# Moving ScalarE's gelu table load behind the next period's copies and norm, and reordering TensorE's waits, in a fused decoder-layer kernel

## The chip, the cores and the metric

One Trainium2 chip. The program runs on 8 cores at once. A core has TensorE (PE, matrix products and transposes), VectorE (DVE), ScalarE (ACT), GpSimd (POOL) and SyncE (SP), each with its own queue that is worked off strictly in order. The metric is device microseconds of the slowest core. In the trace a matmul shows as two records, the load of its weights (PEld) and the pass itself (PE).

## The reference, cut to what matters

One layer over 4 prompts of 4096 rows and 128 samples of 8 rows, width 1024. The mixer computes, for every tile of 128 rows:

```
h = LN0(x)*(1+scale1)+shift1 ;  [q|k|v|zu|zv] = h @ w_in        (1024 -> 512+128+128+512+512)
A = gelu(zu) * (tril(W_s) @ LN(gelu(zv)) + b_s)                  per 128-row chunk, 8 heads
B = softmax over [scores in a 128-wide sliding window, sink] @ v   8 query heads, 2 key heads, partial rotary
x = LN1(alpha*x + gate1 * concat(A, B) @ w_o)
```

and the feed-forward part computes `x = LN2(alpha*x + gate2 * ((silu(h@w_gate) * (h@w_up)) @ w_down))`. The modulation vectors come from `silu(c) @ w_ada + b_ada`.

## The kernel before

Each core has 16 prompt tiles, one halo tile (position 0, keys and values alone) and one tile of samples (position 9, `SMP`). The program has two stages. In the **mixer stage** a loop over periods p = 1 to 18 (`NPOS` = 18) runs on every engine; it is a software pipeline written out by hand: period p projects tile p, finishes the attention and gating of tile p-1, multiplies tile p-1 by w_o, closes tile p-2 (residual and LN1) and transposes the normed input of tile p+1. The **feed-forward stage** then runs over groups of three tiles. Nothing in that stage is touched, except that its first two products stand inside period 18.

All order comes from the position of instructions in an engine's queue and from semaphores. Each `wait_ge` is an instruction of its own in the queue.

TensorE in period p, in order, with the lines of the trace: project_qkv (L762, 8 matmuls of 512 columns and 8 of 256; it ends with `s_zq`), values of tile p-1 (L865, 16 matmuls of 65 columns), gating of tile p-1 (L899, the bias as one matmul of 64 rows by 512 columns, then L901, 8 matmuls), project_v (L762), transpose_qk (L801, 5 transposes, waits for the rotation on VectorE, `s_rot`), in periods 4, 5, 6, 11, 12, 13 a slice of the modulation (`ADA_IN`: L742 or L732), in 7 and 8 the cached keys (`KEYS_IN`: L809), in 14, 16 and 17 a transpose of an FFN input (L944, `PREP`), project_u (L762), the first half of transpose_x of p+1 (L756, waits for gelu of zv, `s_gl`), transpose_mix (L916), the second half of transpose_x (L756, waits for gelu of zu, `s_gu`), scores (L851 and masks L819), project_out of tile p-1 (L929). Period 9 waits, besides, for the samples' modulated input from GpSimd (L624, `s_xp`). Period 10 has values_samples and then transpose_values (L887), which waits for a copy on ScalarE (L1181).

ScalarE in period p: copy_qkv (L1149 copies q and k out of PSUM, L1155 v; ends with `s_vf`), norm_x of p+1 (L1100), in 14, 16, 17 norm_h2 (L1123), norm_close of tile p-2 (L1235, waits for GpSimd's terms L561), gelu_v (L1190), copy_qk_t (L1173), in 7 and 8 a copy of cached keys (L1177), gelu_u (L1197), copy_mix_t (L1208), evac_x (L1115), norm_gv (L1201), the load of exp's table (L1141), exps (L1217, four), the load of gelu's table (L1141). In period 10 the order behind norm_x is gelu_v, the copy L1181, copy_qk_t, norm_close. `table(func, n)` at L1141 is a 1-element activation ahead of which the table is loaded.

VectorE in period p: close_half of tile p-2 twice (L1483, L1487, L1496; L1499 ends it), rotate_qk (L1417 to L1426, waits for `s_vf`), attended (L1448 to L1459), gate_stats (L1315), in 14, 16, 17 evac_h2 (L1402, 8 operations), its half of evac_x (L1347), statistics of tile p+2.

GpSimd in period p: weight loads of that period, terms_close (L553, L555, L561), x1_gain (L593, waits for norm_close), terms_gv, x1_bias (L598), in period 8 modulate_input (L620, L624), gate_values (L605, L609), terms_x of p+2, in 13, 15, 16 terms_h2.

Of the kernel before, what the change touches and what calls it, by code (L numbers as in the profile page):

```python
# [26 lines left out]
NPOS = 18  # L27
# [65 lines left out]
ADA_NO = {}  # L93
# [23 lines left out]
def build_nc():  # L117
# [23 lines left out]
    bsr = din("bsr", [64, 256])  # L141
    hind = din("hind", [64, 512])
    masks = din("masks", [128, 4, 2, 128])
# [14 lines left out]
    with es:  # L158
# [39 lines left out]
        lnv = sb("lnv", [128, 2, D], F32)  # L198
        bsx = sb("bsx", [64, 2, 128], BF16)
        cos_sb = sb("cos_sb", [128, 18, 8], F32)  # L200
# [100 lines left out]
        xinb.append(RR.take(D))  # L301
        ind = RR.take(512, BF16)[0:64, :]
        RRf = RR.t[:].bitcast(F32)
# [21 lines left out]
        def sem(name):  # L325
# [36 lines left out]
                                                            sem("s_mTp"), sem("s_mT"), sem("s_wo"))  # L362
        s_txr, s_mv, s_rs, s_pn, s_x1 = sem("s_txr"), sem("s_mv"), sem("s_rs"), sem("s_pn"), sem("s_x1")

# [355 lines left out]
        def pe_program(e):  # L720
# [25 lines left out]
            def transpose_x(p, half):  # L746
                if half == 0:
                    e.wait_ge(s_xn, p + 1)
                    if p > 1:
                        e.wait_ge(s_gl, p - 1)  # L750
                        if p - 1 in ADA_IN:
                            e.wait_ge(s_ada, ADA_NO[ADA_IN[p - 1][-1]])
                elif p > 1:
                    e.wait_ge(s_gu, p - 1)
                for c in range(4 * half, 4 * half + 4):
                    ins = e.transpose(out=tb(p, c), in_=xn[:, c * 128:(c + 1) * 128], identity=ident[:])  # L756
                if half:
                    ins.then_inc(s_xT, 1)
# [6 lines left out]
            def project_qkv(p):  # L765
                e.wait_ge(s_xa, xa_count(p))
                e.wait_ge(s_xd, p + 1)
                if p == SMP:
                    e.wait_ge(s_xp, 1)
                if p:  # L770
                    project(0, 512, bank(0))
                else:
                    e.wait_ge(d_win[0], 16)
# [13 lines left out]
            def project_u(p):  # L787
                e.wait_ge(s_rot, p + 1)
                if p == 1:
                    e.wait_ge(d_win[2], 16)  # L790
                project(768, 512, bank(0)).then_inc(s_zu, 1)

            def transpose_qk(p):

                e.wait_ge(s_rot, p + 1)
                if p > 2:
                    e.wait_ge(s_txr, p - 2)
                elif p:
                    e.wait_ge(s_kT, p)
                for j in (4,) if p == 0 else (4, 0, 1, 2, 3):  # L800
                    ins = e.transpose(out=bankbf(6)[:, j * 128:(j + 1) * 128], in_=qkb[:, j * 128:(j + 1) * 128], identity=ident[:])  # L801
# [22 lines left out]
            def scores(p):  # L824

                e.wait_ge(s_kT, p + 1)
                if p > 1:
                    e.wait_ge(s_tsg, p - 1)
                else:
                    e.wait_ge(d_mask, 32)  # L830
                if p - 1 in PREP:
                    e.wait_ge(s_h2d, PREP[p - 1] + 1)
                t = tile_of(p)
                if p == SMP:
# [70 lines left out]
            def transpose_mix(p):  # L905
                e.wait_ge(s_tsg, p)
                if 1 < p < NPOS - 1:
                    e.wait_ge(s_txr, p - 1)
                if p + 1 in ADA_IN:
# [3 lines left out]
                if p + 1 in KEYS_IN:  # L913
                    e.wait_ge(s_kTc, KEYS_IN[p + 1] + 1)
                for c in range(8):
                    ins = e.transpose(out=bankbf(mix_bank(p))[:, c * 128:(c + 1) * 128], in_=mixcat[:, c * 128:(c + 1) * 128], identity=ident[:])  # L916
                ins.then_inc(s_mTp, 1)

            def project_out(p):
                e.wait_ge(s_mT, p)  # L920
                if p + 1 < NPOS:
                    e.wait_ge(s_kT, p + 2)
                else:
                    e.wait_ge(s_txr, p - 1)
                if p == 1:
                    e.wait_ge(d_wo, 16)
                for half in range(2):
                    for k in range(8):
# [94 lines left out]
            for p in range(1, NPOS + 1):  # L1023
# [18 lines left out]
                if early:  # L1042
                    if p - 1 != SMP:
                        project_v(p)
                    transpose_qk(p)
                    for c in ADA_IN.get(p, ()):
                        if c // 2 in (2, 5):
# [45 lines left out]
        def act_program(e):  # L1093
# [168 lines left out]
            for p in range(1, NPOS + 1):  # L1262
# [3 lines left out]
                if p + 1 < NPOS:  # L1266
                    norm_x(p + 1)
                if p - 1 in PREP:
                    norm_h2(PREP[p - 1])
# [23 lines left out]
                if early:  # L1293
                    exps(p)
                    table(AF.Gelu_apprx_tanh if p + 1 < NPOS else AF.Silu, 0)

# [12 lines left out]
        def dve_program(e):  # L1309
# [165 lines left out]
            def close_half(p, half):  # L1475
# [15 lines left out]
                else:  # L1491
                    own.done(ins)
                    own.settle()
                    if p > 1:
# [105 lines left out]
            ada(0)  # L1600

            e.wait_ge(d_bsr, 16)
            own.done(e.tensor_copy(out=bsx[:], in_=bsf))
            own.settle()
# [123 lines left out]
def _prep(x_prompt, x_sample, cache_k_win, cache_v_win, c_prompt, c_sample,  # L1728
# [16 lines left out]
    for r in (0, 32):  # L1745
        bsr[r:r + 8, 0:128] = b_s0
        bsr[r:r + 8, 128:256] = np.tile(b_s0[:, :8], (1, 16))
    hind = np.zeros((64, 512), f32)
    for h in range(8):
# [65 lines left out]
```

## Time and profile before

| | |
|---|---|
| median of 3 runs, slowest core | 854.45 us (854.21 to 854.78) |
| the profiled execution's own time | 858.05 us |
| its span on the slowest core (6) | 856.5 us |
| spans of the 8 cores | 846.5 to 856.5 us |
| busy: PE, DVE, ACT, POOL | 779.3, 429.0, 334.2, 259.1 us |
| mean granted TensorE clock, core 6 | 0.978 |
| table loads of ScalarE at L1141 | 36 of 1283 ns |
| first feed-forward matmul (L964) on core 6 | 346.8 us after the start |

Busy time is summed over instructions of an engine; "idle before" in a row is the time for which an engine had nothing running ahead of a group, with what released it. The periods of the mixer stage take some 14 to 20 us each; period 3 starts near 88 us and period 17 ends near 346 us, both counted from the start of the span of core 6.

### The profile page before, as it was taken

How to read it: one execution, taken by the hardware profiler on the slowest of the kernel's cores; microseconds unless marked ns; L12 is line 12 of the kernel's file. 1: busy time of each engine (PE TensorE's matmuls, PEld its weight loads, DVE VectorE, ACT ScalarE, POOL GpSimd, SP SyncE). 2: the span in 40 equal slices, each digit the busy share in tenths (PEclk: the TensorE clock that was granted, in tenths of full speed). 3: DMA queues.
4: the chain of work that ended last, by engine and by line, in shares of the span. 5: the costliest groups of instructions: out<-in, count | busy, mean ns of one | idle time of the engine just before them, and what ended most of it. 6: DMA issues, size and time to landing. Idle time of an engine off the chain costs nothing.

```text
span 856.5 us, 15491 instructions; the slowest of 8 cores (846.5 to 856.5 us)
## 1 busy us (share of the span) xinstructions
PE 779.3 (91%) x5219; PEld 437.6 (51%) x5219; DVE 429.0 (50%) x907; ACT 334.2 (39%) x582; POOL 259.1 (30%) x353
## 2 busy tenths in 40 slices
PE   2747789989999888989999999999999999999995
PEld 0323345554555454555556654665466546654872
DVE  5224277777667677524374426532753175316416
ACT  2236369898778878423103300340034103310210
POOL 5122168778676757530010001100100010001001
PEclk9999999999899899999999999999999999999998
DMA  9999969981349991899342003200230023001201
GB/s 147 163 172 187 152 105 184 194 177 56 113 105 190 198 187 69 166 221 189 66 147 75 1 1 128 95 2 1 102 121 2 1 80 117 1 1 74 75 2 49
DMA packets 49365, 88.03 MB, mean 103 GB/s; under 512 B 8804, under 2 KB 31460, under 8 KB 49256
## 3 DMA queue, kind: packets, MB, share of 16 engines
q0 software_dynamic: 34944, 37.62, 31.5%
q1 hardware_dynamic: 14344, 49.42, 17.4%
q8 instruction: 43, 0.70, 0.3%
q14 instruction: 34, 0.28, 0.1%
HBM read 106.30 MB, written 20.32 MB: 148 GB/s over the span
## 4 chain that ended last, share of the span: by engine, by line
PE 64%; DMA 8%; POOL 8%; issue 8%; DVE 6%; ACT 4%; another core or an unknown queue 1%; DVEq 0%; POOLq 0%; ACTq 0%; SPq 0%
PE ps L991 18%; PE ps L968 17%; PE ps L964 17%; DMA W<-w_in 5%; PE ps L762 4%; PE ps L929 2%; PE ps L732 2%; POOL RX L593 1%; DMA RX<-xs 1%; POOL rstd L555 1%; POOL RX L598 1%; DMA RX<-xp 1%; ACT RX L1235 1%; DMA x1d<-RX 1%
## 5 line engine op out<-in xcount | busy, mean ns | idle before, releaser
L1230 ACT ACTIVATE sg<-ps 128x384 f32<-128x384 f32 (+1 forms) x132 | 62.2, 472 | 328.9 <-PE ps L964 328.9
L1508 DVE TENSOR_TENSOR RH<-sg,ps 128x384 bf16<-128x384 f32 (+1 forms) x132 | 70.0, 531 | 173.7 <-PE ps L968 130.7
L991 PE MATMUL ps<-W,RH 128*128 128x512 bf16 x704 | 152.9, 379 | 0.0
L762 PE MATMUL ps<-W,RH 128*128 128x512 bf16 (+1 forms) x552 | 121.6, 372 | 13.5 <-DMA W<-w_in 9.1
L991 PEld LDWEIGHTS ps<-W,RH 128*128 128x128 bf16 x704 | 68.8, 98 | 82.4
L553 POOL TENSOR_SCALAR rsP<-mvP 128x1 f32<-128x1 f32 x17 | 14.7, 862 | 291.7 <-DVE mvP L1317 285.3
L968 PE MATMUL ps<-RH,RX 128*128 128x384 bf16 (+1 forms) x528 | 93.0, 320 | 0.0
L964 PE MATMUL ps<-RH,RX 128*128 128x384 bf16 (+1 forms) x528 | 92.5, 319 | 0.5 <-DVE RH L1508 0.5
L968 PE MATMUL ps<-RH,WA 128*128 128x384 bf16 (+1 forms) x528 | 91.9, 317 | 0.0
L964 PE MATMUL ps<-RH,WA 128*128 128x384 bf16 (+1 forms) x528 | 91.9, 317 | 0.0
L762 PEld LDWEIGHTS ps<-W,RH 128*128 128x128 bf16 x552 | 54.3, 102 | 66.9 <-issue 24.7
L553 POOL TENSOR_SCALAR rstd<-mv 128x1 f32<-128x1 f32 x52 | 11.6, 222 | 210.7 <-DVE mv L1317 174.6
L968 PEld LDWEIGHTS ps<-RH,RX 128*128 128x128 bf16 x528 | 52.1, 99 | 30.3 <-issue 1.3
L968 PEld LDWEIGHTS ps<-RH,WA 128*128 128x128 bf16 x528 | 51.7, 98 | 29.4
L964 PEld LDWEIGHTS ps<-RH,WA 128*128 128x128 bf16 x528 | 51.3, 98 | 29.5
L964 PEld LDWEIGHTS ps<-RH,RX 128*128 128x128 bf16 x528 | 51.3, 98 | 29.1 <-issue 1.1
L929 PE MATMUL ps<-W,RH 128*128 128x512 bf16 x272 | 63.1, 386 | 1.8 <-DMA W<-w_o 1.3
L1515 DVE TENSOR_TENSOR ps<-ps,gate 128x1024 f32<-128x1024 f32 x15 | 18.5, 1233 | 68.1 <-PE ps L991 68.1
L593 POOL TENSOR_TENSOR RX<-RX,lnv 128x1024 f32<-128x1024 f32 x17 | 40.0, 2356 | 27.9 <-ACT RX L1235 27.9
L1141 ACT ACT_TABLE_LOAD x36 | 46.2, 1283 | 1.9 <-DVE dmy L1568 1.3
L929 PEld LDWEIGHTS ps<-W,RH 128*128 128x128 bf16 x272 | 25.8, 99 | 34.9 <-issue 7.6
L598 POOL TENSOR_TENSOR RX<-RX,lnv 128x1024 f32<-128x1024 f32 x17 | 40.1, 2357 | 0.3
(173 smaller groups left out, 985.7 us busy)
## 6 DMA issues: line engine op xcount, KB each, us to landing
RR<-x1d SPq DMA_DIRECT2D x24, 512.0 KB, 3.3
RX<-w_ada POOLq DMA_DIRECT2D x11, 1024.0 KB, 24.7
x1d<-RX SPq DMA_DIRECT2D x17, 512.0 KB, 6.8
yp<-RR SPq DMA_DIRECT2D x15, 512.0 KB, 2.6
RX<-xp SPq DMA_DIRECT2D x12, 512.0 KB, 6.9
xa<-x1d SPq DMA_DIRECT2D x10, 512.0 KB, 5.1
W<-w_down POOLq DMA_DIRECT2D x2, 2048.0 KB, 28.0
WA<-w_gate POOLq DMA_DIRECT2D x1, 2816.0 KB, 28.2
```

Source lines behind the costliest of these rows:

```text
L553: own.done(e.tensor_scalar(out=rstd_[:], in0=mv_[:, 1:2], scalar1=EPS, scalar2=None, op0=ALU.add))
L593: own.done(e.tensor_tensor(out=x1s[m % 2], in0=x1s[m % 2], in1=lnv[:, 0, :], op=ALU.mult))
L598: e.tensor_tensor(out=x1s[m % 2], in0=x1s[m % 2], in1=lnv[:, 1, :], op=ALU.add).then_inc(s_x1, 1)
L762: ins = e.matmul(out=out[:, 0:w], lhsT=hT[:, k, :], rhs=w_in_sb[:, k, c0:c0 + w], start=(k == 0), stop=(k == 7))
L929: ins = e.matmul(out=bank(6 + half), lhsT=mixcatT[:, k, :], rhs=w_o_sb[:, k, half * 512:(half + 1) * 512], start=(k == 0), stop=(k == 7))
L964: ins = e.matmul(out=bank(ba)[:, 0:N], lhsT=wg[:, k, fl * 128:(fl + 1) * 128], rhs=h2T[g % 2][:, k, 0:N], start=(k == 0), stop=(k == 7))
L968: ins = e.matmul(out=bank(ba + 1)[:, 0:N], lhsT=wu[:, k, fl * 128:(fl + 1) * 128], rhs=h2T[g % 2][:, k, 0:N], start=(k == 0), stop=(k == 7))
L991: ins = e.matmul(out=bank(b + half), lhsT=hidT[:, f, t * 128:(t + 1) * 128], rhs=wd_sb[:, f, half * 512:(half + 1) * 512], start=(f == 0), ...
L1141: own.done(e.activation(out=dmy[:, n:n + 1], in_=dmy[:, 2 + n:3 + n], func=func))
L1230: e.activation(out=sg[:, (f % 2) * 384:(f % 2) * 384 + N], in_=bank(2 * (f % 2))[:, 0:N], func=AF.Silu).then_inc(s_si, 1)
L1508: e.tensor_tensor(out=hidT[:, f, 0:N], in0=sg[:, (f % 2) * 384:(f % 2) * 384 + N], in1=bank(2 * (f % 2) + 1)[:, 0:N], op=ALU.mult).then_in ...
L1515: own.done(e.tensor_tensor(out=f_, in0=f_, in1=(gate_s if q == SQ else gate2)[:], op=ALU.mult))
```

## The change

Six edits. In every period from 2 to 17 ScalarE loads gelu's table behind copy_qkv and norm_x, instead of behind the exponentials of the period before; the number of loads stays. TensorE's waits are put in another order, and three that others imply are dropped. transpose_qk waits for the first half of the close alone (`s_b6`), and the modulation slices and cached keys, which use bank 7, wait for the whole (`s_txr`). On VectorE a new semaphore stands where the own one stood. The bias matmul of gating gets 128 rows instead of 64, the lower 64 being zero (`bsx`, `ind`). One memset at the start fills them.

```diff
 def transpose_x(p, half):
     if half == 0:
+        if p - 1 in ADA_IN:
+            e.wait_ge(s_ada, ADA_NO[ADA_IN[p - 1][-1]])
         e.wait_ge(s_xn, p + 1)
         if p > 1:
             e.wait_ge(s_gl, p - 1)
-            if p - 1 in ADA_IN:
-                e.wait_ge(s_ada, ADA_NO[ADA_IN[p - 1][-1]])
 def project_qkv(p):
-    e.wait_ge(s_xa, xa_count(p))
-    e.wait_ge(s_xd, p + 1)
     if p == SMP:
         e.wait_ge(s_xp, 1)
+    e.wait_ge(s_xd, p + 1)
+    e.wait_ge(s_xa, xa_count(p))
 def project_u(p):
-    e.wait_ge(s_rot, p + 1)
 def transpose_qk(p):
-    e.wait_ge(s_rot, p + 1)
     if p > 2:
-        e.wait_ge(s_txr, p - 2)
+        e.wait_ge(s_b6, p - 2)
     elif p:
         e.wait_ge(s_kT, p)
+    e.wait_ge(s_rot, p + 1)
 def scores(p):
-    e.wait_ge(s_kT, p + 1)
-    if p > 1:
-        e.wait_ge(s_tsg, p - 1)
-    else:
+    if p == 1:
         e.wait_ge(d_mask, 32)
     if p - 1 in PREP:
         e.wait_ge(s_h2d, PREP[p - 1] + 1)
+    e.wait_ge(s_kT, p + 1)
 def transpose_mix(p):
-    e.wait_ge(s_tsg, p)
-    if 1 < p < NPOS - 1:
-        e.wait_ge(s_txr, p - 1)
     if p + 1 in ADA_IN:
...
     if p + 1 in KEYS_IN:
         e.wait_ge(s_kTc, KEYS_IN[p + 1] + 1)
+    if 1 < p < NPOS - 1:
+        e.wait_ge(s_txr, p - 1)
+    e.wait_ge(s_tsg, p)
 def project_out(p):
-    e.wait_ge(s_mT, p)
-    if p + 1 < NPOS:
-        e.wait_ge(s_kT, p + 2)
-    else:
-        e.wait_ge(s_txr, p - 1)
     if p == 1:
         e.wait_ge(d_wo, 16)
+    if p + 1 == NPOS:
+        e.wait_ge(s_txr, p - 1)
+    e.wait_ge(s_mT, p)
 # TensorE, period p, behind transpose_qk(p)
+    if p in ADA_IN or p in KEYS_IN:
+        e.wait_ge(s_txr, p - 2)
 # ScalarE, period p
     if p + 1 < NPOS:
         norm_x(p + 1)
+    if 1 < p < NPOS:
+        table(AF.Gelu_apprx_tanh, 0)
...
     if early:
         exps(p)
-        table(AF.Gelu_apprx_tanh if p + 1 < NPOS else AF.Silu, 0)
+    if p + 1 == NPOS:
+        table(AF.Silu, 0)
 # VectorE, close_half, first half
-    own.done(ins)
-    own.settle()
+    ins.then_inc(s_b6, 1)
+    e.wait_ge(s_b6, p)
 # VectorE, start, and the tiles of the bias
-bsx = sb("bsx", [64, 2, 128], BF16)
+bsx = sb("bsx", [128, 2, 128], BF16)
-ind = RR.take(512, BF16)[0:64, :]
+ind = RR.take(512, BF16)
+own.done(e.memset(bsx[64:128, :, :], 0.0))
-own.done(e.tensor_copy(out=bsx[:], in_=bsf))
+own.done(e.tensor_copy(out=bsx[0:64, :, :], in_=bsf))
```

## Rows read from the trace of the kernel before

**Rows 1.** Waits of TensorE: total us, times, longest us.
```profile
PE ps L801 <- DVE RH L1426: 11.5, 11, 3.1
PE ps L851 <- DVE RH L1402: 3.3, 2, 1.7
PE ps L762 <- POOL RH L624: 1.5, 1, 1.5
PE ps L887 <- ACT WA L1181: 1.0, 1, 1.0
```
**Rows 2.** Timeline of ScalarE around period 11: start us, us, what [idle before].
```profile
229.84 2.04 ACT L1217 ACTIVATE RH<-ps 128x512 bf16<-128x512 f32 x4
231.90 1.28 ACT L1141 ACT_TABLE_LOAD   x1
...
233.31 0.67 ACT L1149 CAST RH<-ps 128x640 bf16<-128x640 f32 x1
...
234.04 1.25 ACT L1100 ACTIVATE RH<-RX,nmr,rstd 128x1024 bf16<-128x1024 f32 x1
235.25 1.24 ACT L1235 ACTIVATE RX<-RX,nmr,rstd 128x1024 f32<-128x1024 f32 x1
```
**Rows 3.** Timeline of TensorE, period 11.
```profile
230.02 2.76 PE L762 MATMUL ps<-W,RH 128*128 128x512 bf16 x16
232.62 0.65 PE L865 MATMUL ps<-vext,RH 128*128 128x65 bf16 x16
233.20 0.39 PE L899 MATMUL ps<-RR,bsx 64*128 64x512 bf16 x1
233.52 0.41 PE L901 MATMUL ps<-RH,RR 128*128 128x64 bf16 x8
233.76 1.89 PE L762 MATMUL ps<-W,RH 128*128 128x512 bf16 x8
235.83 0.44 PE L801 MATMUL ps<-ident,RH 128*128 128x128 bf16 x5 [0.18 <-issue]
```
**Rows 4.** Timeline of VectorE, last operation of the rotation in period 11.
```profile
235.34 0.23 DVE L1426 TENSOR_TENSOR RH<-RH 128x80 bf16<-128x80 f32 x1
```
**Rows 5.** Timeline of ScalarE, copy_qkv in period 15.
```profile
302.05 0.69 ACT L1149 CAST RH<-ps 128x640 bf16<-128x640 f32 x1 [3.63 <-PE ps L762]
```
**Rows 6.** Timeline of ScalarE, gelu_u in period 9.
```profile
205.15 0.62 ACT L1197 ACTIVATE RH<-ps 128x512 f32<-128x512 f32 x1
```
**Rows 7.** Timeline of TensorE, second half of transpose_x in period 9.
```profile
205.91 0.38 PE L756 MATMUL ps<-ident,RH 128*128 128x128 bf16 x4 [0.34 <-ACT RH L1197]
```
**Rows 8.** Timeline of GpSimd, x1_gain in periods 4 and 5.
```profile
128.73 2.36 POOL L593 TENSOR_TENSOR RX<-RX,lnv 128x1024 f32<-128x1024 f32 x1 [1.55 <-ACT RX L1235]
...
143.43 2.35 POOL L593 TENSOR_TENSOR RX<-RX,lnv 128x1024 f32<-128x1024 f32 x1 [1.54 <-ACT RX L1235]
```
**Rows 9.** Timeline of ScalarE, norm_close in periods 8 and 9.
```profile
186.35 1.24 ACT L1235 ACTIVATE RX<-RX,nmr,rstd 128x1024 f32<-128x1024 f32 x1 [0.55 <-POOL nmr L561]
...
202.47 1.24 ACT L1235 ACTIVATE RX<-RX,nmr,rstd 128x1024 f32<-128x1024 f32 x1 [0.22 <-POOL nmr L561]
```
**Rows 10.** Timeline of ScalarE, norm_x and the samples' copy in period 10.
```profile
216.60 1.24 ACT L1100 ACTIVATE RH<-RR,nmr,rstd 128x1024 bf16<-128x1024 f32 x1 [2.02 <-POOL nmr L561]
...
218.22 0.99 ACT L1181 COPY WA<-ps 65x1024 f32<-65x1024 f32 x1
```
**Rows 11.** Timeline of TensorE, project_out in period 14.
```profile
294.13 5.17 PE L929 MATMUL ps<-W,RH 128*128 128x512 bf16 x16
```
**Rows 12.** Timeline of TensorE, transpose_qk in period 16.
```profile
320.49 0.44 PE L801 MATMUL ps<-ident,RH 128*128 128x128 bf16 x5 [2.43 <-DVE RH L1426]
```
**Rows 13.** Timeline of ScalarE, norm_h2 in period 17.
```profile
334.61 1.26 ACT L1123 ACTIVATE xn<-xa,nmr,rstd 128x1024 bf16<-128x1024 f32 x1
```
**Rows 14.** Timeline of TensorE, scores in period 17.
```profile
341.23 0.61 PE L851 MATMUL ps<-RH 64*128 64x512 bf16 x4 [1.59 <-DVE RH L1402]
```
**Rows 15.** Page, the costliest groups: busy us, mean ns, idle before.
```profile
L1141 ACT ACT_TABLE_LOAD x36 | 46.2, 1283 | 1.9 <-DVE dmy L1568 1.3
```

More of the change, by code:

```diff
@@ L141, in build_nc @@
     bsr = din("bsr", [64, 256])
-    hind = din("hind", [64, 512])
+    hind = din("hind", [128, 512])
     masks = din("masks", [128, 4, 2, 128])
@@ L362, in build_nc @@
                                                             sem("s_mTp"), sem("s_mT"), sem("s_wo"))
-        s_txr, s_mv, s_rs, s_pn, s_x1 = sem("s_txr"), sem("s_mv"), sem("s_rs"), sem("s_pn"), sem("s_x1")
+        s_b6, s_txr, s_mv, s_rs, s_pn, s_x1 = sem("s_b6"), sem("s_txr"), sem("s_mv"), sem("s_rs"), sem("s_pn"), sem("s_x1")
         s_gv, s_kTcp, s_kTc, s_ptc, s_pvc, s_oc = sem("s_gv"), sem("s_kTcp"), sem("s_kTc"), sem("s_ptc"), sem("s_pvc"), sem("s_oc")
@@ L1747, in _prep @@
         bsr[r:r + 8, 128:256] = np.tile(b_s0[:, :8], (1, 16))
-    hind = np.zeros((64, 512), f32)
+    hind = np.zeros((128, 512), f32)
     for h in range(8):
```

## The prediction

> **What bounds the kernel now.** I read the waits of TensorE first, then the timelines of ScalarE, TensorE, VectorE and GpSimd period by period. The change only touches the mixer stage, about the first 346 us. TensorE's largest wait there that the change could shorten is for the rotation: 11.5 us in 11 waits [rows 1]. The reader is to see how that wait comes about in an ordinary period, 11. project_qkv ends at 230.02 + 2.76 = 232.78 [rows 3]. ScalarE's exponentials end at 231.88, gelu's table and its one-element activation follow, and copy_qkv starts at 233.31 [rows 2]: the load keeps ScalarE for 233.31 - 231.90 = 1.41 us. The rotation ends at 235.34 + 0.23 = 235.57 [rows 4], 2.26 after the copy starts, and transpose_qk starts at 235.83 [rows 3], 0.26 later. So the load is on TensorE's path. But not with 1.41 us: where ScalarE stood idle for the projection, the copy started at 302.05 [rows 5], 0.15 after project_qkv's last record ended (301.90 by the same timeline). In period 11 a copy without the load ahead of it would start at 232.78 + 0.15 = 232.93, 0.38 earlier, no more; the other 1.03 us of the load lie in time in which ScalarE would have waited for TensorE anyway.
>
> The second thing to see is that some periods are not set by this wait at all. In periods 4 to 7 GpSimd goes round without a pause: from one x1_gain to the next 143.43 - 128.73 = 14.70 us, its only idle time above the 0.2 to 0.5 us between its own operations being the 1.54 us of norm_close on ScalarE [rows 8] (the next two rounds are 14.73 and 14.98). gelu_v stands behind that norm_close, and both halves of transpose_x wait for the gelus. In periods 9 and 10 what ends TensorE's waits is ScalarE's queue.
>
> **The change part by part.** Constants: the load costs 1.41 where it stands. From the copy's start to norm_x 0.73 (234.04 - 233.31), from norm_x to the next instruction 1.16 to 1.21 (235.25 - 234.04) [rows 2]. A single TensorE wait is followed by its transpose 0.14 after the producer's end (205.15 + 0.62 = 205.77, then 205.91 [rows 6, 7]); with a second wait behind it, as now before transpose_qk, 0.26 (above). So each wait put behind the one that blocks costs about 0.11, and each taken from there saves it.
>
> New rule for an ordinary period: copy at project_qkv's end + 0.15, norm_close not before copy + 0.73 + 1.2 + 1.41 = + 3.3; rotation's end at copy + 2.26, transpose_qk 0.14 later, so 2.55 after project_qkv's end, where it is 3.05 now.
>
> Periods 1 to 3: 0. TensorE waits there for weights from DMA and then for the close on VectorE, which end 1 to 3 us after anything that ScalarE does.
>
> Periods 4 to 7: 0. transpose_qk would be 0.2 to 0.8 earlier, and the bias matmul 0.2, but the ring of GpSimd is untouched: norm_close is ready before GpSimd's terms in all four (copy + 3.3 is 0.3 to 0.9 ahead of its present start). If that cover were gone, 2.1 us would be gained here (0.5, 0.3, 0.5 and 0.8).
>
> Periods 7 and 8: transpose_mix now waits last for the copy of the cached keys, which blocks it; the change puts two more waits behind it, 0.2 each time. In 8 norm_close starts at 186.35 on GpSimd's release [rows 9]; by the new rule at 186.84, + 0.49. GpSimd continues from it without a pause to L624, for which TensorE waits 1.5 us at the start of period 9 [rows 1], so the 0.49 come through whole; and the wait for L624 had stood last and now has two behind it, + 0.21. Sum + 0.70.
>
> Period 9: ScalarE had its table during a wait of 2.1 us for TensorE, so the load was free. Now it stands between norm_x and norm_close. norm_close starts 0.22 after ScalarE is ready [rows 9]; the load makes it later by 1.41 less that and less 0.1 in the spacing, + 1.09. gelu_v, gelu_u and the second transpose_x, already waiting for ScalarE [rows 7], follow: + 1.09.
>
> Period 10: norm_x waits 2.02 for GpSimd [rows 10], again free time in which the table had been loaded. The load now follows norm_x and delays gelu_v and the copy at 218.22 [rows 10], for which TensorE waits 1.0 us [rows 1]: + 1.41 in full.
>
> Periods 11, 12, 13: transpose_qk from 3.05, 3.00 and 2.94 to 2.55 behind project_qkv: - 0.50, - 0.43, - 0.37, together - 1.30. For this TensorE must be free. In 11 it is free at 233.76 + 8 x 0.216 = 235.49 [rows 3], that is 2.71 behind; here the wider bias matmul counts. L899 to L901 takes 0.32 for 512 columns against 0.216 in L762, and 16 matmuls of L865 take 0.58 up to L899 where at 0.030 (L901: 0.24 for 8) they would take 0.48 [rows 3]: 0.10 on either side, so 2.51. gelu_v is later by 1.0 in 11, and its release of transpose_x then falls together with TensorE's arrival (both at 238.14); in 12 and 13 a modulation slice of 3.6 us stands in front.
>
> The Trainium skill, "TensorEngine Tiling (Array Packing)", Key Properties, says that a change of tiling mode drains TensorE; the 0.10 on either side of the 64-row matmul agree. By that rule alone, counted in all 17 gatings, it would give 3.3 us, and the periods in which something else ends last take that away again.
>
> Period 14: + 0.11. GpSimd's weight issues hold norm_close, the table hides behind that; scores waits for evac_h2 and then for one more wait.
>
> Period 15: ScalarE waited 3.63 for the projection [rows 5], so the load was free; now gelu_v is 0.9 later and both halves of transpose_x 0.6. But period 16 has TensorE idle for 2.43 on a VectorE chain that starts from a transfer of x [rows 12], with over 1 us to spare: 0 for the two, less 0.12 for the wait order.
>
> Period 17: there is no norm_x. The load stands directly ahead of norm_h2, which moves from 334.61 [rows 13] to 334.38 + 1.41 = 335.79, + 1.18. gelu_v + 1.18, statistics and evac_h2 on VectorE + 0.73 (they had 0.4 of other work there), scores, waiting for evac_h2 [rows 14], + 0.84 with the wait order; the exponentials, through GpSimd's terms of gv, + 1.18, and values of tile 17 + 1.04. The last gating saves 0.20.
>
> Sum: 0.70 + 1.09 + 1.41 - 1.30 + 0.11 - 0.12 + 1.04 - 0.20 = + 2.7 us on the profiled 858.05 us. The memset (a small tile at the start, beside DMA waits) and the new semaphore on VectorE (one wait for another) cost 0. The profiled execution is 3.6 above the median; carried over, 854.45 + 2.7 = 857.2.
>
> Unknown: TensorE's clock. After waits of 1.7 and 1.7 us the 16 matmuls of project_out took 5.17 us [rows 11] where others take 3.6, and the same is seen behind the 2.43 of rows 12. Such a stretch costs 1.6. The change makes waits longer in 9, 10 and 17 and shorter elsewhere; bounds: one such stretch less (- 1.6), two more (+ 3.2); I take 0, nearest to the rows of period 9, where 1.5 us did nothing.
>
> The load has 1283 ns [rows 15] and 1.41 with all that follows. The Trainium skill, "ScalarE: Activation LUTs", What ACT_TABLE_LOAD costs, gives 2.66 us for a switch with a drain; the timeline contradicts it here. With 2.66 the moved loads of 8, 9, 10 and 17 would cost 1.25 each more and the estimate would be about + 7.7.
>
> **The rivals.** (a) **TensorE is the bound everywhere**, the ring of GpSimd and the late gelus give way. For it: it is busy for 779.3 of 856.5 us, with idle times in 4 to 7 of a few tenths. Against: rows 8. Then 2.1 in 4 to 7 and 0.2 for the bias in about 14 further periods (2.8) come off: 2.7 - 4.9 = - 2.2, 852.3. This is the case on the other side; it decides from the point at which GpSimd's round in 4 to 7 becomes shorter than 14.7. (b) **The clock**: longer waits in 9, 10 and 17 bring one or two low stretches: 858.8 to 860.4. (c) **The two signs cancel**: ScalarE's delays in 9 or 17 are half hidden (a gelu arrives when TensorE is late anyway): + 1, 855.4. (d) The change doesn't do what it says: if a copy or norm needed gelu's table, a load would still stand ahead of it; nothing moves but the waits, about 854. The 36 loads [rows 15] for 36 dummy activations speak against. (e) A switch with a 2.66 us drain, 862.
>
> **How the numbers follow.** What can be told from no change is 0.2%, 1.7 us. Chances: forecast 0.36, (b) 0.22, (c) 0.20, (a) 0.15, (d) 0.04, (e) 0.03. Slower takes the forecast, (b), (e) less its lower edge, 0.58; same takes (c), (d) and that edge, 0.25; faster (a) and the luckier part of the clock, 0.17. Range 852.4 to 860.4: from (a) to two low stretches.
>
> **What would show it.** In the changed profile copy_qkv starts 0.15 behind project_qkv and transpose_qk 2.55 behind it in 11 to 13; GpSimd's rounds in 4 to 7 stay at 14.7; TensorE waits over 2 us for L1181 in period 10 and about 1 us for gelu_v in 9; L899 to L901 is 0.22; the first L964 on core 6 starts near 349.5. I am wrong if the rounds of 4 to 7 shorten, or if the waits in 9, 10 and 17 do not grow.

## The result, and the profile after

The changed kernel takes 862.64 us (median of 16 runs, 860.96 to 866.28) against 855.74 us for the kernel before, timed beside it (16 runs). The ratio is 1.0086, 95% interval 1.0072 to 1.0100: about 7 us slower. In some executions the cores of one die run in a second, slower state at a lower granted clock; every ratio and interval here compares executions without it. The forecast was 2.7 us slower and a range up to 860.4; the direction was right, the size was not, and the time lies outside the range.

The page of the changed kernel, slowest core (0): span, then busy time and share of each engine.

```profile
span 860.6 us, 15451 instructions; the slowest of 8 cores (856.5 to 860.6 us)
PE 775.2 (90%) x5219; PEld 435.6 (51%) x5219; DVE 428.4 (50%) x908; ACT 334.4 (39%) x582; POOL 258.7 (30%) x353
L1227 ACT ACTIVATE sg<-ps 128x384 f32<-128x384 f32 (+1 forms) x132 | 62.0, 471 | 329.9 <-PE ps L959 329.9
```

No engine works noticeably longer: ScalarE is busy for 334.4 us where it was 334.2, and TensorE for 767.5 to 775.2 us over the eight cores where it was 770.8 to 779.3. The loss is waiting. Here are TensorE's waits on core 6 in the changed kernel (total us, times, longest), the core whose waits [rows 1] shows:

```profile
PE ps L800 <- DVE RH L1426: 11.8, 10, 3.2
PE ps L848 <- DVE RH L1402: 5.0, 3, 2.0
PE ps L939 <- ACT xn L1120: 4.0, 4, 1.8
PE ps L756 <- ACT RH L1187: 3.7, 6, 1.3
PE ps L884 <- ACT WA L1178: 2.6, 1, 2.6
PE ps L762 <- POOL RH L624: 1.6, 1, 1.6
PE ps L732 <- ACT RH L1187: 1.6, 2, 1.1
```

The same view of the kernel before, core 6, has two further rows to set beside these:

```profile
PE ps L944 <- ACT xn L1123: 2.2, 1, 2.2
PE ps L756 <- ACT RH L1190: 1.7, 1, 1.7
```

L800 is the old L801, L848 the old L851, L939 the old L944, L884 the old L887, L1187 gelu_v (old L1190). The wait for the rotation, which the move was to shorten, stands at 11.8 us. Others grew: 5.0 for evac_h2 (3.3 before), 2.6 for the samples' copy (1.0), 4.0 for norm_h2 (2.2), 3.7 for gelu_v ahead of transpose_x (1.7), and 1.6 for gelu_v in the middle of a modulation slice, L732, which TensorE did not wait for before.

To see where the time goes I read the start of scores (L851, in the changed kernel L848) in every period from the timelines of all 8 cores, took the differences between successive periods and their median over the cores. The first column is before, in us; the others are the difference to it. A period that contains a late transfer or a low stretch of the clock differs between executions and cores by 1 us or more (4, 7, 8, 10, 15, 16; in the kernel before, period 8 takes 14.12 to 15.05 over the cores); the others mostly repeat within 0.3. Period 3 is left out: waits for transfers spread it from 28 to 34 us over the cores.

```
period   before   changed   e1 table   e2 no     e3 early  e4 early  e9 early  e11 early
                            alone      move      12,13     9,10      11        15,16
4         15.38    -0.93     -0.16     -0.46     -0.38     -0.49     -0.13     -0.94
5         14.62    -0.02     -0.09     -0.12     -0.02     -0.02     -0.02     -0.01
6         14.68    -0.04     -0.04     -0.02     -0.04     -0.04     -0.04     -0.04
7         15.88    +0.32     -0.04     +0.17     +0.13     +0.44     +0.13     +0.12
8         14.60    +0.65     +0.90     +0.53     +0.95     +0.65     +0.65     +0.65
9         15.71    +1.00     +1.18     -0.39     +1.00     -0.15     +1.00     +1.00
10        18.39    +2.13     +2.15     -1.34     +2.15     -0.76     +1.84     +2.32
11        14.32    -0.19     -0.10     +0.02     -0.25     -0.17     +0.10     -0.27
12        17.09    +1.06     +0.97     -0.02     +1.06     +1.05     +0.35     +1.06
13        17.03    +0.42     +0.41     +0.04     +0.05     +0.41     +0.41     +0.41
14        18.16    +0.11      0.00     +0.19     +0.10     +0.11     +0.19     +0.11
15        14.93    +0.64     +0.67     -0.13     +0.72     -0.91     +0.72     -0.13
16        17.67    -0.11     -0.21     +0.31     -0.09     -0.08     -0.01     +0.04
17        15.20    +0.97     +0.87     +0.12     +0.97     +0.97     +0.97     +0.97
```

From scores of period 3 to scores of period 17 the changed kernel takes 6.2 us longer (median over the cores). The median span from the first L964 to the end (509.5 us) changes by under 0.2: all of the loss is in the mixer stage.

Period 11 shows both sides of the move. ScalarE of the changed kernel, core 6, start us, us, what [idle before]:

```profile
232.69 0.69 ACT L1146 CAST RH<-ps 128x640 bf16<-128x640 f32 x1 [0.93 <-PE ps L762]
...
233.44 1.25 ACT L1097 ACTIVATE RH<-RX,nmr,rstd 128x1024 bf16<-128x1024 f32 x1
234.71 1.28 ACT L1138 ACT_TABLE_LOAD   x1
...
236.11 1.23 ACT L1232 ACTIVATE RX<-RX,nmr,rstd 128x1024 f32<-128x1024 f32 x1
237.25 0.57 ACT L1187 ACTIVATE RH<-ps 128x512 f32<-128x512 f32 x1
```

Set against [rows 2]: copy_qkv now finds ScalarE idle for 0.93 us, where the load had stood. From the copy to norm_close there are 3.42 us (236.11 - 232.69) where there were 1.94. And TensorE, core 6:

```profile
229.78 2.76 PE L762 MATMUL ps<-W,RH 128*128 128x512 bf16 x16
232.38 0.65 PE L862 MATMUL ps<-vext,RH 128*128 128x65 bf16 x16
232.87 0.38 PE L896 MATMUL ps<-RR,bsx 128*128 128x512 bf16 x1
233.09 0.40 PE L898 MATMUL ps<-RH,RR 128*128 128x64 bf16 x8
...
235.13 0.44 PE L800 MATMUL ps<-ident,RH 128*128 128x128 bf16 x5
```

project_qkv ends at 232.54, the copy starts 0.15 later and transpose_qk 2.59 later, against 3.05 in [rows 3]; forecast were 0.15 and 2.55. L896 to L898 is 0.22 for 0.32.

### The profile page after: what moved, and what is told of

Read it like the earlier page. It is cut to its first block, busy times and chain, and to the rows that moved or that the text cites. A ratio compares the mean times of both kernels' runs of the same rounds, so it can differ in the third digit from the quotient of the medians.

```text
span 860.6 us, 15451 instructions; the slowest of 8 cores (856.5 to 860.6 us)
## 1 busy us (share of the span) xinstructions
PE 775.2 (90%) x5219; PEld 435.6 (51%) x5219; DVE 428.4 (50%) x908; ACT 334.4 (39%) x582; POOL 258.7 (30%) x353
## 4 chain that ended last, share of the span: by engine, by line
PE 64%; POOL 9%; issue 8%; DMA 7%; ACT 5%; DVE 5%; another core or an unknown queue 1%; DVEq 0%; POOLq 0%; ACTq 0%; SPq 0%
PE ps L986 18%; PE ps L959 17%; PE ps L963 17%; DMA W<-w_in 5%; PE ps L762 5%; PE ps L924 3%; POOL RX L593 2%; ACT RX L1232 2%; PE ps L732 1%; POOL RX L598 1%; DMA x1d<-RX 1%; POOL RH L605 1%; DMA RX<-xp 1%; ACT L1138 1%; POOL rstd L555 1%
## 5 line engine op out<-in xcount | busy, mean ns | idle before, releaser
L762 PE MATMUL ps<-W,RH 128*128 128x512 bf16 (+1 forms) x552 | 118.9, 366 | 13.7 <-DMA W<-w_in 9.2
L1138 ACT ACT_TABLE_LOAD x36 | 46.2, 1283 | 1.9 <-DVE dmy L1568 1.3
```

What stands on the lines that cost most here:

```text
L762: ins = e.matmul(out=out[:, 0:w], lhsT=hT[:, k, :], rhs=w_in_sb[:, k, c0:c0 + w], start=(k == 0), stop=(k == 7))
L1138: own.done(e.activation(out=dmy[:, n:n + 1], in_=dmy[:, 2 + n:3 + n], func=func))
```

## The experiments

Each kernel was timed against the kernel before on the same chip, in five rounds. A period's "early" table is the one behind the exponentials of the period before, its "late" table the one behind norm_x.

**e1: the move of the table alone.** The kernel before with

```diff
                 if p + 1 < NPOS:
                     norm_x(p + 1)
+                if 1 < p < NPOS:
+                    table(AF.Gelu_apprx_tanh, 0)
...
-                    table(AF.Gelu_apprx_tanh if p + 1 < NPOS else AF.Silu, 0)
+                if p + 1 == NPOS:
+                    table(AF.Silu, 0)
```

> The kernel before with one edit, the move of gelu's table load behind norm_x; waits and bias matmul as before. Theory A (the move makes the whole loss: it stands ahead of gelu_v and its followers in periods 8, 9, 10, 12, 13, 15 and 17): + 6 to + 9 us, ratio 1.007 to 1.0105. Theory B (half of the loss comes from the new order of TensorE's waits, which puts waits behind the blocking one in periods 7, 8, 9 and 14): + 3 to + 5 us, 1.0035 to 1.006. Theory C (the wider bias matmul costs): the move alone is even faster than before, 0.997 to 1.000.

Measured: 1.0076 (1.0055 to 1.0097). Theory A; the interval contains the changed kernel's own ratio. The column e1 has nearly the changed kernel's numbers period by period.

**e2: everything but the move.** The changed kernel with every table early:

```diff
+EARLY = set(range(2, NPOS))
...
-                if 1 < p < NPOS:
+                if 1 < p < NPOS and p not in EARLY:
                     table(AF.Gelu_apprx_tanh, 0)
...
                 if p + 1 == NPOS:
                     table(AF.Silu, 0)
+                elif p + 1 in EARLY:
+                    table(AF.Gelu_apprx_tanh, 0)
```

> The changed kernel with gelu's table loaded behind the exponentials again in every period; reordered waits, s_b6 and the 128-row bias matmul stay. Theory A: - 2 to 0 us against the kernel before (transpose_qk 0.1 and the bias 0.2 us earlier where nothing else ends last), ratio 0.9975 to 1.000. Theory B: + 3 to + 4 us, 1.0035 to 1.005. Theory C: above 1.002.

Measured: 1.0009 (0.9995 to 1.0022): no difference that can be told, and not the half of the loss that theory B wanted. Periods 9, 12, 13, 15 and 17 are back within 0.4 of before. Period 7 has + 0.17 (16.04 to 16.09 on all eight cores, where seven of them had 15.88 or 15.89): that is the 0.2 that the forecast gave to two more waits behind the copy of the cached keys. Period 8 has + 0.53 here but - 0.35 in e6, which has the same waits, so what the waits cost there is not shown.

**e3: early tables in 12 and 13.** The changed kernel with `EARLY = {12, 13}` in the two conditions:

```diff
-                if 1 < p < NPOS:
+                if 1 < p < NPOS and p not in EARLY:
                     table(AF.Gelu_apprx_tanh, 0)
...
                 if p + 1 == NPOS:
                     table(AF.Silu, 0)
+                elif p + 1 in EARLY:
+                    table(AF.Gelu_apprx_tanh, 0)
```

> The changed kernel, but periods 12 and 13 get their gelu table behind the exponentials of the period before, as in the kernel before; all others keep it behind norm_x. Theory A2 (in 12 and 13 the second half of the modulation slice, L732, waits for gelu_v, which the late table delays; my forecast had taken a gain of 0.8 us there): 2 to 2.5 us less than the changed kernel's + 7, so + 4.5 to + 5.5 us against before, ratio 1.005 to 1.0065, and no wait for gelu_v in L732. If the clock, not gelu_v, made the miss: no change from the changed kernel, 1.008 to 1.009.

Measured: 1.0069 (1.0045 to 1.0094), inside whose interval both expectations lie; the periods decide. Period 13 lost its + 0.42 (to + 0.05). Period 12 kept its + 1.06, with its own table early: the theory was wrong for that period. What ends last there is gelu_v behind norm_close, and norm_close waits now for GpSimd (1.58, where the kernel before has 0.51 on this core). ScalarE in period 12 on core 7:

```profile
253.61 1.24 ACT L1234 ACTIVATE RX<-RX,nmr,rstd 128x1024 f32<-128x1024 f32 x1 [1.58 <-POOL nmr L563]
254.75 0.58 ACT L1189 ACTIVATE RH<-ps 128x512 f32<-128x512 f32 x1
```

And one round earlier, in period 11, GpSimd's x1_gain had waited for the norm_close that stood behind period 11's late load, here in the changed kernel on core 7. Then comes TensorE in period 12 on the same core, first before, where the slice runs through, and then changed, with the wait that comes of it:

```profile
240.76 2.36 POOL L593 TENSOR_TENSOR RX<-RX,lnv 128x1024 f32<-128x1024 f32 x1 [2.52 <-ACT RX L1232]
```

```profile
247.61 3.61 PE L732 MATMUL ps<-RX,RH 128*128 128x512 bf16 x16
```

```profile
252.87 1.89 PE L732 MATMUL ps<-RX,RH 128*128 128x512 bf16 x8
255.90 1.89 PE L732 MATMUL ps<-RX,RH 128*128 128x512 bf16 x8 [1.15 <-ACT RH L1187]
```

The wait of x1_gain was 1.54 in every round of [rows 8]; it is 2.52 here. The slice L732 of periods 12 and 13 has a second half that waits for gelu_v, since it writes the bank that gelu_v reads.

**e9: an early table in 11 alone**, `EARLY = {11}` in the same two conditions, to tell that chain from period 12's own load.

> The changed kernel, but period 11 alone gets its gelu table behind the exponentials of the period before. In the changed kernel period 12 is 1.06 us longer than before, also where period 12 itself had the early table. Theory D (the late norm_close of period 11 makes x1_gain on GpSimd late, with it gate_values, terms, the weight issue and the norm_close of period 12, for whose gelu_v the modulation slice waits): period 12 loses its + 1.06, to within 0.2 us of before, and no L732 waits for gelu_v there; period 13 keeps about + 0.4; the whole kernel 0.8 to 1.1 us less than the changed one, + 6, ratio 1.0065 to 1.0075. If period 12 had its loss from the wait order or the clock, it keeps it.

Measured: 1.0073 (1.0049 to 1.0096). Period 12 falls from + 1.06 to + 0.35, period 11 gives its 0.3 gain back (- 0.19 to + 0.10), 13 keeps + 0.41. So two thirds of period 12's loss come from the late table of the period before it, through GpSimd. The rest is its own load, which theory D had not expected: norm_close now starts behind the load without waiting for GpSimd, and the slice still waits. The two paths run side by side, so their shares do not add up: taking away the load of 12 alone (e3) gave nothing there, and with both early (e2) the loss is gone (- 0.02). Core 7, norm_close and the slice:

```profile
249.10 1.23 ACT L1234 ACTIVATE RX<-RX,nmr,rstd 128x1024 f32<-128x1024 f32 x1
...
250.95 1.89 PE L734 MATMUL ps<-RX,RH 128*128 128x512 bf16 x8 [0.41 <-ACT RH L1189]
```

**e4: early tables in 9 and 10**, `EARLY = {9, 10}`.

> The changed kernel, but periods 9 and 10 get their gelu table early; all others keep it behind norm_x. My forecast's steps (+ 1.1 for period 9 and + 1.4 for period 10) give 2.5 us less than the changed kernel, + 4.5 against before. With the longer low stretch of TensorE's clock behind the wait for L1181 that most cores show (period 10 costs 2.1 to 2.4 us on them) it is 3 to 3.7 us less, + 3.3 to + 4, ratio 1.004 to 1.0047.

Measured: 1.0033 (1.0019 to 1.0047), 4.5 us below the changed kernel's 1.0086, which is more than either expectation. Period 9 goes from + 1.00 to - 0.15, as the forecast's step of 1.1 has it. Period 10 goes from + 2.13 to - 0.76, more than 1.4. Core 1, TensorE in period 10, before and then changed:

```profile
216.42 0.70 PE L887 MATMUL ps<-RH,WA 65*128 65x65 f32 x8 [0.96 <-ACT WA L1181]
...
220.33 0.41 PE L756 MATMUL ps<-ident,RH 128*128 128x128 bf16 x4
...
222.70 3.63 PE L929 MATMUL ps<-W,RH 128*128 128x512 bf16 x16
```

```profile
221.98 1.10 PE L884 MATMUL ps<-RH,WA 65*128 65x65 f32 x8 [2.64 <-ACT WA L1178]
...
226.28 0.63 PE L756 MATMUL ps<-ident,RH 128*128 128x128 bf16 x4
...
229.01 3.18 PE L924 MATMUL ps<-W,RH 128*128 128x512 bf16 x14
```

The wait is 1.68 longer, and the same work behind it, from the samples' transposes to project_out, takes 7.03 us (229.01 - 221.98) for 6.28: the transposes run at 1.10 and 0.63 for 0.70 and 0.41. (In the last line 2 of the 16 matmuls lie outside the stretch shown.) The windows view of that core, columns from, to, length, busy of PE, PEld, DVE, ACT, POOL, then the granted clock, DMA share, GB/s. First before, the stretch that holds L887, then two of the changed kernel:

```profile
214.70:218.00 3.30, 2.02 (x16) 1.28 (x17) 0.43 (x4) 3.30 (x5) 0.27 (x1) 0.84 0.73 250
```

```profile
219.00:222.00 3.00, 0.36 (x6) 0.22 (x4) 0.00 (x0) 2.99 (x5) 0.14 (x1) 0.78 1.00 321
222.00:226.00 4.00, 4.00 (x16) 2.07 (x17) 2.37 (x6) 1.56 (x2) 2.23 (x1) 0.50 0.17 68
```

From 222 on the granted clock is 0.50, that is 1.2 GHz, after 3 us in which TensorE was busy for 0.36. Before, on core 1, it fell only while L887 ran (0.88 over its 0.70 us). In the kernel before, core 6 had the low clock ahead of these transposes too, and with the change its period 10 grew by 1.14 us only; core 2 had no low clock in period 10 at all, and its period grew by 3.74.

So the column "before" of period 10 itself contains low clock on seven cores of eight, and + 2.13 is too small a measure of the load's cost there. e2 (- 1.34) and e5 below, which leaves ScalarE as it was and has 17.04 to 17.07 on all eight cores, show the period without it. Over all profiles of this case, the 72 cores of kernels with an early table in 10 take 17.0 to 17.1 us without low clock (39 cores) or 18.0 to 19.3 with it (33), 17.7 in the mean. The 40 cores with a late table all have low clock and take 19.6 to 20.8, 20.4 in the mean. By this the late table costs 2.7 in period 10. Beside the 1.41 of the load, about 1.3 of that is the clock. e4's 4.5 us in time, less the 1.15 of period 9, would leave even 3.4.

**e11: early tables in 15 and 16**, `EARLY = {15, 16}`.

> The changed kernel with the gelu tables of periods 15 and 16 early. My forecast had 15's + 0.6 absorbed by the wait of period 16; in the changed kernel it is not, since norm_h2 of period 16 stands behind the load. If so, period 15 loses its + 0.64 and period 16 has no wait for norm_h2 (0.5 to 1 us): 0.6 to 1 us less than the changed kernel, ratio 1.0065 to 1.008. If the load has nothing to do with it: as the changed kernel.

Measured: 1.0079 (1.0061 to 1.0096); by time it can't be told from the changed kernel. In the periods, 15 goes from + 0.64 to - 0.13. This period takes one of two lengths by the clock, with and without a low stretch: 15.65 and 14.02 with a late table, 14.80 and 13.16 in e11, so the late table costs about 0.85 in either; the - 0.91 of e4 is the absence of the low stretch. That the 0.64 were not taken back in period 16, as I had it, is seen in the changed kernel (core 7): the rotation's wait did shrink, and norm_h2, behind the load, came in its place.

```profile
323.42 0.44 PE L800 MATMUL ps<-ident,RH 128*128 128x128 bf16 x5 [1.48 <-DVE RH L1426]
324.85 0.61 PE L939 MATMUL ps<-ident,xn 128*128 128x128 bf16 x8 [0.99 <-ACT xn L1120]
```

With both tables early the transposes of L939 follow without a wait (e11, core 7); the wait for the rotation is the one that ends last again, 2.26 us.

**e5: the 128-row bias matmul alone.** The kernel before with `bsx` and `ind` of 128 rows (and the input that fills `ind`), the memset and nothing else of the diff.

```diff
-bsx = sb("bsx", [64, 2, 128], BF16)
+bsx = sb("bsx", [128, 2, 128], BF16)
...
-ind = RR.take(512, BF16)[0:64, :]
+ind = RR.take(512, BF16)
...
+own.done(e.memset(bsx[64:128, :, :], 0.0))
...
-own.done(e.tensor_copy(out=bsx[:], in_=bsf))
+own.done(e.tensor_copy(out=bsx[0:64, :, :], in_=bsf))
```

> The kernel before with the bias matmul of gating on 128 rows instead of 64 and nothing else. L899 to L901 falls from 0.32 to 0.22 us and L865 to L899 by 0.10, 0.2 us in each of 17 gatings. If TensorE alone bound the stage: - 3.3 us, 0.996. By my reading the rotation, GpSimd or a gelu ends last behind nearly every gating and takes it back: - 0.5 to 0, ratio 0.9985 to 1.001, with transpose_qk unchanged against project_qkv's end and a longer wait before it.

Measured: 1.0010 (0.9993 to 1.0026). transpose_qk stands 3.05, 3.00 and 2.93 us behind project_qkv's end in 11, 12 and 13, as before (3.05, 3.00, 2.94 on core 6): the 0.2 us are waited away.

**e6: the wait order and s_b6 alone.** e2 with the 64-row bias matmul.

```diff
 # against e2
-bsx = sb("bsx", [128, 2, 128], BF16)
+bsx = sb("bsx", [64, 2, 128], BF16)
...
-ind = RR.take(512, BF16)
+ind = RR.take(512, BF16)[0:64, :]
...
```

> The kernel before with the wait order and s_b6 alone (64-row bias matmul, every table early). Saved 0.11 us at transpose_qk where nothing else ends last, paid 0.2 in 7 and 8 behind the cached keys and at the samples' input, 0.1 in 14: - 1 to + 1 us, ratio 0.999 to 1.001, period 8 about 0.4 longer than before.

Measured: 0.9996 (0.9981 to 1.0011). Nothing that can be told. Period 8 was 0.35 shorter and period 7 1.28 longer in the profiled execution; the 0.4 that I expected in 8 is not seen apart from that.

**e7: GpSimd's weight issues behind terms_close.** The forecast gave periods 4 to 7 nothing because GpSimd's round sets them. This takes the suspected bound away: the issues move into the 1.54 us in which GpSimd waits for norm_close.

```diff
 # pool_program, top of a period
+                if mixed(a):
+                    terms_close(a)
                 if p == 4:
                     load_ada(7)
                     load_ada(8)
...
                 if mixed(a):
-                    terms_close(a)
                     x1_gain(a)
```

> The kernel before with one edit on GpSimd: the weight issues of a period stand behind terms_close instead of ahead of it, where GpSimd waits 1.54 us for norm_close. If GpSimd's round sets periods 4 to 7 it falls from 14.7 by up to 1 us, but TensorE is idle for under 1 us in 44 there, so 0.1 to 0.4 us a period come out; period 14, whose transposes wait 1.67 us for gelu_v behind three issues, is 1 to 2 us shorter. In all - 2 to - 3.5 us, ratio 0.996 to 0.998. If GpSimd only follows TensorE: 0.999 to 1.001.

Measured: 1.0060 (1.0037 to 1.0082), slower, against the expectation. The mixer stage did what was expected: 4.6 us less from period 3 to 17, 3.3 without period 10's clock (- 0.36, - 0.35 and - 1.46 in 5, 6 and 7, - 2.19 in 14; + 1.34 in 8 and + 0.68 in 16 go against it, and period 10 has - 1.33, as in e5). But the rest grew by 5.4 us. TensorE's waits in the feed-forward stage on core 5, where before there was none for a transfer:

```profile
PE ps L965 <- DMA RX<-w_up: 8.7, 1, 8.7
```

On GpSimd, same core, the issues of w_down and w_up in periods 18 and 19, before and then in e7:

```profile
338.53 0.99 POOL L549 DMA_DIRECT2D W<-w_down  x1
...
351.74 0.99 POOL L546 DMA_DIRECT2D RX<-w_up  x1
```

```profile
346.11 0.99 POOL L549 DMA_DIRECT2D W<-w_down  x1 [0.22 <-issue]
...
354.31 0.99 POOL L546 DMA_DIRECT2D RX<-w_up  x1 [0.36 <-issue]
```

terms_close of period 18 waits for VectorE, and an issue put behind it waits along: 7.6 us for w_down. w_up is issued only 2.6 us later, but takes 28.9 us to land where it took 13.1, so its data are 18 us late. w_down is still under way for the first 11.8 us of that, until 366.1, where before it had overlapped w_up for 3.6 us, until 355.3. That w_down holds up w_up is argued from this overlap and not shown by itself; e12 puts both issues back together.

**e8: e7's issues with e2's other edits.**

```diff
 # e2 and e7 together
+                if mixed(a):
+                    terms_close(a)
                 if p == 4:
                     load_ada(7)
...
```

> The changed kernel with every gelu table early again (reordered waits and the 128-row bias matmul stay) and GpSimd's weight issues behind terms_close. With GpSimd's round out of the way the earlier transpose_qk and the 0.2 us of the bias matmul count in periods 4 to 7 too: 1 to 2 us less than the issues alone, - 3 to - 5 us against before, ratio 0.994 to 0.9965. If the waits and the bias give nothing anywhere: the same as the issues alone.

Measured: 1.0051 (1.0033 to 1.0070), with the same wait for w_up (0.7 to 8.0 us over the cores); the waits and the bias gave nothing that shows beside it.

**e12: only the issues of periods 4 to 14 behind terms_close**, those of 18 and 19 ahead of it as before.

```diff
+                if p == NPOS:
+                    e.wait_ge(s_zu, NQ)
+                    load_down(*WD[0], d_wd[0])
...
+                if mixed(a):
+                    terms_close(a)
                 if p == 4:
                     load_ada(7)
...
```

> The kernel before with GpSimd's weight issues of periods 4 to 14 behind terms_close; those of periods 18 and 19 stay ahead of it. With all of them behind, the mixer stage had become 4.6 us shorter and the feed-forward stage 5.4 us longer, because the first piece of w_down was issued 7.6 us later and held up the piece of w_up behind it. If so: the 4.6 us stay and the 5.4 go, - 3.5 to - 5 us, ratio 0.994 to 0.996, no wait for w_up in the feed-forward stage. If the feed-forward stage is longer because its weights meet other transfers: 1.002 to 1.005.

Measured: 0.9971 (0.9957 to 0.9985), 2.5 us faster than the kernel before; only this kernel and e13 lie below it with their whole interval. It is less than the 3.5 to 5 expected, though the stage sums of its profile keep - 4.1 in the mixer stage and show no loss behind it (- 0.7; waits for w_up of at most 1.6 us). Of the - 4.1, - 1.34 is period 10, which e2 and e5 show as well: it is the clock in the profile of the kernel before and no gain of e12. That leaves 3.5 of the 4.8 in all. GpSimd's rounds 4 to 5 of this kernel on its slowest core:

```profile
127.08 2.39 POOL L593 TENSOR_TENSOR RX<-RX,lnv 128x1024 f32<-128x1024 f32 x1
...
139.89 0.99 POOL L538 DMA_DIRECT2D RX<-w_ada  x1 [0.32 <-issue]
141.12 2.35 POOL L593 TENSOR_TENSOR RX<-RX,lnv 128x1024 f32<-128x1024 f32 x1 [0.25 <-ACT RX L1236]
```

14.04 us from gain to gain where [rows 8] has 14.70, and the wait for norm_close is 0.25 for 1.54.

**e13: e12 with e2's other edits.**

```diff
 # e2 and e12 together
+                if p == NPOS:
+                    e.wait_ge(s_zu, NQ)
+                    load_down(*WD[0], d_wd[0])
...
```

> The same issues, and on top the changed kernel's wait order, s_b6 and 128-row bias matmul, with every gelu table early. If these give something once GpSimd's round is out of the way: 1 to 2 us less than the issues alone, ratio 0.992 to 0.995. If, as the stage sums of the earlier run suggest, they give nothing or cost a little in periods 7 to 9: the same as the issues alone or up to 1 us more.

Measured: 0.9977 (0.9959 to 0.9996), not to be told from e12. So the waits and the wide bias give nothing that can be measured even with GpSimd's round shortened.

## Why the prediction was wrong in size, step by step

- **copy_qkv 0.15 and transpose_qk 2.55 behind project_qkv:** held, 0.15 and 2.59, and 2.58 as the median over the cores in 11, 12 and 13. TensorE's wait for L1181 in 10 is over 2 us as forecast (2.6). The sign set for the first feed-forward matmul, 349.5 on core 6, was a poor one: core 6 had been the slowest core before (346.8) and came to 348.3, while the median over the cores went from 341.7 to 349.4, much more than the forecast.
- **Periods 5 and 6: 0.** Held (- 0.02, - 0.04), and for the reason given: e12 shortens them by shortening GpSimd's round alone. Period 4 has - 0.93 in the changed kernel and - 0.13 to - 0.94 elsewhere; it follows a transfer and proves nothing.
- **Periods 7 and 8: + 0.70.** Measured + 0.97, but both periods differ between executions by more than this miss; e1, with the old waits, has + 0.86 for the two. The term is of the right size and no part of it can be told from another.
- **Period 9: + 1.09.** Held, + 1.00, and e4 takes it away.
- **Period 10: + 1.41.** A term mis-sized: + 2.13 against one profile, 2.7 by the mean of all profiles. The wait grew from 0.96 to 2.64 on core 1 as forecast, and the granted clock was already at its lower level when the work behind it began, another 0.75 there. The forecast had named the clock and taken 0 for it; it took about 1.3.
- **Periods 11 to 13: - 1.30.** This is the step that failed, by 2.6 us, more than half of the miss: measured - 0.19, + 1.06, + 0.42. The gain at transpose_qk was there; what it met was not looked at. First, norm_close has a second reader: x1_gain on GpSimd, and through its round the norm_close of the next period. I had checked the late gelu_v of 11 against TensorE alone (e9: two thirds of period 12's loss). Second, I wrote that in 12 and 13 "a modulation slice of 3.6 us stands in front" of transpose_x. The second half of that slice itself waits for gelu_v; the slice was no cover but the first reader (e3 for 13, e9 for the rest of 12).
- **Period 14: + 0.11.** Held.
- **Periods 15 and 16: - 0.12.** Failed: + 0.53. The idle time of period 16 did swallow the delay at transpose_qk, and the next thing in the queue, norm_h2, carried it. The forecast does not mention norm_h2 of period 16.
- **Period 17: + 1.04.** Held, + 0.97.
- **The last gating - 0.20:** not seen (+ 0.16 from scores of 17 to the first feed-forward matmul).
- **Sum:** the missed terms are 2.6 (11 to 13), 0.7 (10), 0.65 (15 and 16), 0.4 (the end) and 0.3 (7 and 8); with + 2.7 that is 7.3, near the 7 measured. The sum is over median periods of one execution each and no proof to tenths: with 1.3 for period 10 in place of 0.7 it would be 7.9.
- **Rivals:** (a) fell: GpSimd's rounds of 4 to 7 stayed (14.61, 14.65 and 14.95 us on core 6, for 14.70, 14.73 and 14.98), and e5 shows the 0.2 us of the bias matmul waited away. (b) was right in kind for period 10: every core with a late table has low clock there, at about 1.3 us. (c) fell: periods 9 and 17 grew by 1.00 and 0.97, not by half. (d) fell: copy_qkv starts 0.15 behind the projection, no load ahead of it. (e) named 862 us, next to the 862.64 measured, and fell all the same: the load costs 1.40 (234.71 to 236.11) at its new place, not 2.66, and the agreement is luck. The Trainium skill, "ScalarE: Activation LUTs", What ACT_TABLE_LOAD costs, gives about 1283 ns for the load, with which the trace's 1.28 agrees, and about 1380 ns for a drain, which this trace does not show.

What stays open is the last 1 us between e12's 2.5 us in time and the 3.5 us in the sums of its profiled execution that are left without period 10's clock; the spans of the cores in one execution differ by 8 us, and one profile a kernel does not settle it.

## What to carry to other kernels

In this kernel an engine's idle time in front of an instruction was free room for a table load; before moving a load out of it, look where that idle time is in every period, not in the ordinary one, and count what the new place stands ahead of. For each instruction that becomes late, list all its readers on all engines and follow each for one more round; "something long stands in front" is no cover until its own waits have been read. An issue of a transfer may be moved into an engine's wait if the instruction that it is put behind does not itself wait long for someone else, as e7 and e12 show.

## What was not expected of the hardware

A wait of 2.64 us on TensorE was followed on core 1 by transposes at 1.10 us for 0.70 (granted clock 0.50, where it was 0.88 over them before). A delay of about 1.7 us cost 2.4 there. The wait alone does not decide it: on core 4 of the changed kernel the same wait of 2.64 left the transposes at 0.69 and full clock, and the clock fell behind them. And 0.2 us of TensorE's work, taken out of each of 17 gatings, could not be measured at all (e5, 1.0010).
